# A streaming-encoder trunk on eight cores: the spans requested one unit sooner, and eight modulation tiles moved to the value stages

## Chip, cores and metric

One Trainium2 chip, eight cores, one program on each. The cores share nothing but the memory: each computes the output of its own 128 of the 1024 tokens, and for that it reads all weights. The time is device microseconds of the slowest core, the median of several runs.

## What is computed

The reference is a trunk of two layers, width 1024, 1024 tokens, all in float32. Both layers are modulated: a vector c gives shifts, scales and gates by `silu(c) @ ada_w + ada_b`.

```
c_act = silu(c)
for l in range(2):
    sh1, sc1, g1, sh2, sc2, g2 = split(c_act @ ada_w[l] + ada_b[l], 6)
    h = modulate(rmsnorm(x, norm_mix[l]), sh1, sc1)
    y = hgrn2_mixer(h, ...) if l == 0 else swa_sink_mixer(h, k_band, v_band, ...)
    x = x + g1 * y
    h = modulate(rmsnorm(x, norm_mlp[l]), sh2, sc2)
    x = x + g2 * (square(relu(h @ mlp_w1[l])) @ mlp_w2[l])
    if l == 0:
        k_band, v_band = shared_kv(x, c_act, ...)     # its own modulation, kv_ada_w
return rmsnorm(x, final_norm)
```

The first mixer is a gated linear recurrence: gates f, values i, queries q, output gates g, eight heads of 128, computed in chunks with sums of log f over spans of tokens. The second is attention in a window of 128 tokens with sinks, 16 query heads, 4 shared key heads.

## The kernel before

**Order.** The kernel is written by hand as five instruction streams, one for each engine, in program order, tied by semaphores. Stages in time: norm and first modulation; gates of the first group of four heads (`f0`), values of the first group (`i0`), gates and values of the second group (`f1`, `i1`), all for 1024 tokens; then only for the core's own 192 tokens: queries `q` with the span sums of log f, output gates `g`, scores and their merging, `out`, the first MLP `w1` and `w2`, keys and values `kv`; then for 128 tokens: attention queries `sq`, attention, `so`, and the second MLP `m1` and `m2`.

**Weights.** They come in 188 units of 128 x 1024 floats (512 KB). SyncE requests units in order; a raw unit goes into one of the slots of `raw`. ScalarE rounds it to float32r (`w_hi`, L543, called through `hi_upto`), VectorE makes the remainder (`w_lo`, L884, `lo_upto`), and TensorE uses both, three products for each. From unit `q` on `raw` has seven slots (`raw_slot`); until then four are used for weights and the last three (`LENT`) are lent to the modulation. The first unit that goes into a lent slot (units `q`+4, `q`+5 and `q`+6) waits for the last modulation tile of that slot, and since SyncE works in order, all that stands behind it waits too:

```
if raw_before(u) == 0 and u >= PARTS["q"]:
    last = max(t for t in range(ADA_BEFORE) if ada_slot(t) == ADA_SLOTS + raw_slot(u) - RAW_EARLY)
    eng.wait_ge(ada_done, last + 1)
```

**Modulation.** `c_act @ ada_w` is done on VectorE: 112 tiles of 128 x 1024, each a multiply with a sum over its 1024 columns (`ada_tile`, L891). GpSimd requests the tiles (L506, 512 KB each), into a ring of six slots before tile `ADA_BEFORE`, of three slots after it; each request waits for the reduction that used its slot. Where the reductions stand in VectorE's order is written in tables: `ADA_GATES` and `ADA_VALUES` (so many after each value tile n, in both groups), `ADA_QUERIES`, `ADA_W2` (after each of the eight product tiles of `w2`) and `ADA_Q1` (in the attention's queries, ahead of the scores' maxima, `maxima`, L1217).

**Spans.** `spans_in`, a matrix of zeros and ones (128 x 1472 floats), sums log f over spans of tokens. SyncE requests it (L480) when `kt_done` has reached 14: its place overlaps buffers that are used until then. ScalarE copies it to float32r (L688), after the key copies (L664, L665), and only then TensorE may start the first query tile and `span_sums`. VectorE makes the low parts of log f for them (`log_f_lo`, L1076).

**Around the gates.** VectorE computes log f and the keys' argument (L988, L992); ScalarE makes keys from it (`own_keys`, L613), and TensorE, after gate tile 5 of the second group, waits for them ahead of the first argument product (`args(1)`).

**Last units.** Twelve units at the end go to other places in one request each (`last_units`, L454), after all 112 reductions.

Of the kernel before, what the change touches and what calls it, by code (L numbers as in the profile page):

```python
# [21 lines left out]
KT = D // P  # L22
# [21 lines left out]
RAW, SPLIT = 7, 5  # L44
# [6 lines left out]
ADA_FIRST = 2 * KT  # L51

ADA_GATES, ADA_VALUES, ADA_QUERIES, ADA_W2, ADA_Q1 = (
    ((0, 3, 2), (12, 8, 3)), (1, 3, 3, 3, 4, 4, 4, 3), (0,) * KT, (3, 3, 2, 2, 2, 2, 0, 0), (2, 2))
ADA_BEFORE = ADA_TILES - sum(ADA_W2) - sum(ADA_Q1)
assert ADA_FIRST + sum(map(sum, ADA_GATES)) + 2 * sum(ADA_VALUES) + sum(ADA_QUERIES) == ADA_BEFORE

# [1 line left out]
RAW_EARLY = RAW - LENT  # L59


def ada_slot(t):
    return (t - ADA_FIRST) % (ADA_SLOTS + LENT) if t < ADA_BEFORE else (t - ADA_BEFORE) % ADA_SLOTS
# [24 lines left out]
PARTS = {}  # L88
# [13 lines left out]
def raw_slot(u):  # L102
    return u % RAW_EARLY if u < PARTS["q"] else (u - PARTS["q"]) % RAW
# [6 lines left out]
def raw_before(u):  # L110
    return max([v + 1 for v in range(u) if raw_slot(v) == raw_slot(u)], default=0)
# [27 lines left out]
def build(nc, xT, weights, ada, cbc_in, cols, consts_in, spans_in, masks_in, fin_in, out):  # L139
# [3 lines left out]
    with ctx:  # L143
# [204 lines left out]
        def raw_place(u):  # L348

            if u >= FIRST_EXTRA:  # L350
                i, at = extra_group(u)
                return extra_places[i][:, at, :]
            return raw[:, raw_slot(u), :]
# [8 lines left out]
        def wait(eng, s, v):  # L362

            if v > 0:
                eng.wait_ge(s, v)
# [42 lines left out]
        def ada_place(a):  # L408

            if a < 8:  # L410
                return ada_h[:, a, :]
            return {11: ada_z[:, 0, :], 12: ada_z[:, 1, :], 13: ada_lo[:, :],
                    14: sq_all[:, 1, :], 15: ada_hi[:, :]}.get(a, ada_ring(a))
# [17 lines left out]
        @block.sync  # L431
        def _(eng):

            def first_ada(a):
                eng.dma_start(ada_place(a), ada[a]).then_inc(first_in[a // 2], 16)

            def unit(u):

                wait(eng, lo_done, raw_before(u))
# [4 lines that stand above are left out]
                eng.dma_start(raw_place(u), weights[u]).then_inc(raw_in[raw_slot(u)], 16)  # L444

            def last_units():

                eng.wait_ge(pa_free, OWN_AT["kv"] + 4)
                eng.wait_ge(ada_done, ADA_TILES)
                u = FIRST_EXTRA  # L450
                for i, (place, n) in enumerate(zip(extra_places, EXTRA_GROUPS)):
                    if place in (raw_hq, raw_xq):
                        eng.wait_ge(q_ready, 2)
                    eng.dma_start(place[:, :, :], weights[u:u + n].rearrange("u p n -> p u n")).then_inc(extra_in[i], 16)  # L454
                    u += n

            for k in range(KT):
                eng.dma_start(x_all[:, k, :], xT[k]).then_inc(x_in[k], 16)  # L458
                if k == 5:
                    eng.dma_start(cact[:, 0, :], cbc_in).then_inc(tables_in, 16)  # L460
            eng.dma_start(vecs[:, :], cols).then_inc(cols_in, 16)
            for a in range(ADA_FIRST):
                if a == 6:
                    eng.dma_start(consts[:, :], consts_in).then_inc(const_in, 16)
                if a == 14:
                    eng.wait_ge(sums_done, 1)
                if a in (2, 4, 8, 12):
                    unit((2, 4, 8, 12).index(a))
                first_ada(a)
            for u in range(4, FIRST_EXTRA):  # L470
                if u == PARTS["so"] + RAW:
                    last_units()
                if u == 8:

                    eng.wait_ge(h_ready, KT)
                    eng.dma_start(stage[:, :], masks_in).then_inc(tables_in, 16)
                if u == PARTS["q"] + SPLIT:

                    wait(eng, kt_done, GROUPS * (TILES - 1))
                    eng.dma_start(spans_raw[:, :], spans_in).then_inc(tables_in, 16)  # L480
                unit(u)
            wait(eng, f_step, 6)
            eng.dma_start(out, y1[:, :]).then_inc(out_done, 16)
            eng.wait_ge(out_done, 16)
# [1347 lines left out]
```

## Time and profile before

| | |
|---|---|
| median of 3 runs | 770.93 us (769.87 to 788.24) |
| the profiled execution | 778.56 us |
| its span on the slowest core (core 2) | 776.7 us |
| spans of the eight cores | 755.9 to 776.7 us |
| TensorE busy | 661.1 us, 85% of the span |
| VectorE busy | 575.8 us, 74% |
| ScalarE busy | 405.7 us, 52% |
| GpSimd busy | 68.7 us, 9% |
| moved by DMA | 166.50 MB, mean 214 GB/s |

The profile is one execution of the program, with a trace for every core; the page is that of the slowest. "Idle before" an instruction is the time in which its engine did nothing ahead of it, and the arrow names what ended that. TensorE is abbreviated PE, its weight loads PEld, VectorE DVE, ScalarE ACT, GpSimd POOL and SyncE SP; a "q" behind a name is the queue in which an engine issues transfers.

### The profile page before, as it was taken

To read this page: it belongs to the slowest core of one execution; us is meant where nothing else is said; L and a number is where in the kernel's file an instruction comes from. 1 tells how busy PE (TensorE), PEld (TensorE's weight loads), DVE (VectorE), ACT (ScalarE), POOL (GpSimd) and SP (SyncE) were. 2 spreads that over 40 slices of the span, in tenths; PEclk is the share of its full clock that TensorE was granted. 3 is DMA by queue.
4 is the path that set the end of the run, shared out by engine and by line. 5 is a ranking of instruction groups with operands and counts; after the bars stand their busy time and mean duration, and the time that the engine had idled before them with its cause. 6 is when DMAs were issued, how large, how long until landed. Compare 5 with 4: busy or idle time off the path is not lost.

```text
span 776.7 us, 9583 instructions; the slowest of 8 cores (755.9 to 776.7 us)
## 1 busy us (share of the span) xinstructions
PE 661.1 (85%) x3520; PEld 565.6 (73%) x3520; DVE 575.8 (74%) x914; ACT 405.7 (52%) x602; POOL 68.7 (9%) x116
## 2 busy tenths in 40 slices
PE   3179688999999959887877999999969658699995
PEld 1068556788777859886777999999958447488784
DVE  1798259767888545696668899988867565799795
ACT  4564662133561248621555666654545645688772
POOL 0000002313213200000000000011100130000000
PEclk9679899999999989997978999999988769799998
DMA  8987065979759865340125577899983593599820
GB/s 256 331 277 242 14 212 172 322 279 328 247 168 306 321 229 168 131 133 32 29 70 160 162 221 234 226 295 331 325 320 109 152 387 89 177 326 359 292 115 27
DMA packets 45486, 166.50 MB, mean 214 GB/s; under 512 B 4944, under 2 KB 5072, under 8 KB 45440
## 3 DMA queue, kind: packets, MB, share of 16 engines
q1 hardware_dynamic: 31280, 114.24, 44.7%
q0 software_dynamic: 14160, 51.65, 20.2%
q8 instruction: 28, 0.46, 0.3%
q14 instruction: 18, 0.15, 0.1%
HBM read 165.35 MB, written 0.52 MB: 214 GB/s over the span
## 4 chain that ended last, share of the span: by engine, by line
PE 49%; issue 19%; DVE 15%; DMA 10%; ACT 4%; POOL 1%; SPq 1%; ACTq 0%; DVEq 0%; POOLq 0%
PE bank L1307 48%; DMA raw<-in_weights 6%; DMA ada_raw<-in_ada 4%; DVE w_lo L884 3%; DVE e_b L1028 2%; DVE ada_raw L891 1%; DMA spans_raw<-in_spans 1%; ACT w_hi L543 1%; POOL p_b L522 1%; DVE bank L992 1%; SPq L458 1%; DVE a_own L1062 1%; DVE xn L1145 0%; DVE lf_ring L988 0%; DVE hl L1141 0%
## 5 line engine op out<-in xcount | busy, mean ns | idle before, releaser
L884 DVE TENSOR_TENSOR w_lo<-raw,w_hi 128x1024 fp32r<-128x1024 f32 x176 | 211.3, 1220 | 49.5 <-ACT w_hi L543 47.2
L1307 PE MATMUL bank<-w_hi,h 128*128 128x512 f32 x640 | 205.9, 403 | 19.9 <-DVE h L428 16.0
L543 ACT ACTIVATE w_hi<-raw 128x1024 fp32r<-128x1024 f32 x176 | 184.3, 1056 | 52.0 <-PE bank L1307 25.9
L1307 PEld LDWEIGHTS bank<-w_hi,h 128*128 128x128 f32 x640 | 121.7, 193 | 49.6 <-issue 20.5
L1307 PE MATMUL bank<-w_lo,h 128*128 128x512 f32 x320 | 127.3, 398 | 0.0
L1307 PE MATMUL bank<-hl,w_hi 128*128 128x384 f32 x288 | 89.4, 380 | 9.2 <-DVE hl L1141 9.2
L891 DVE CUSTOM_DVE_ANT_0 ada_raw<-ada_raw,cact 128x1024 f32<-128x1024 f32 x60 | 72.1, 1222 | 17.5 <-DMA ada_raw<-in_ada 16.8
L1307 PE MATMUL bank<-hl,w_lo 128*128 128x192 f32 x288 | 74.7, 259 | 0.0
L1307 PE MATMUL bank<-hid,w_hi 128*128 128x384 f32 x256 | 72.9, 359 | 0.0
L1307 PEld LDWEIGHTS bank<-w_lo,h 128*128 128x128 f32 x320 | 61.5, 192 | 13.8
L1307 PEld LDWEIGHTS bank<-hl,w_hi 128*128 128x128 f32 x288 | 56.7, 197 | 11.2 <-issue 9.8
L1307 PE MATMUL bank<-hid,w_lo 128*128 128x192 f32 x256 | 64.1, 250 | 0.0
L506 POOL DMA_DIRECT2D ada_raw<-in_ada x57 | 30.8, 540 | 349.4 <-DVE ada_sum L891 349.4
L1307 PEld LDWEIGHTS bank<-hl,w_lo 128*128 128x128 f32 x288 | 58.1, 202 | 0.0
L658 ACT ACTIVATE t_b<-bank 128x192 f32<-128x192 f32 x68 | 22.5, 331 | 62.2 <-PE bank L1307 62.2
L891 DVE CUSTOM_DVE_ANT_0 raw<-raw,cact 128x1024 f32<-128x1024 f32 x39 | 46.6, 1222 | 7.4 <-DMA raw<-in_ada 7.2
L1307 PE MATMUL bank<-h,w_hi 128*128 128x384 f32 x128 | 40.8, 382 | 11.8 <-ACT spans L688 8.9
L1307 PEld LDWEIGHTS bank<-hid,w_lo 128*128 128x128 f32 x256 | 48.9, 191 | 0.0
L1307 PEld LDWEIGHTS bank<-hid,w_hi 128*128 128x128 f32 x256 | 48.1, 188 | 0.0
L647 ACT ACTIVATE v_ring<-bank 128x512 f32<-128x512 f32 x12 | 7.2, 597 | 65.1 <-PE bank L1307 65.1
L1307 PE MATMUL bank<-w_hi,hid 128*128 128x512 f32 x128 | 39.8, 392 | 1.5 <-DVE w_lo L884 1.5
L1307 PEld LDWEIGHTS bank<-h,w_hi 128*128 128x128 f32 x128 | 25.8, 201 | 13.0 <-issue 9.1
(236 smaller groups left out, 1043.5 us busy)
## 6 DMA issues: line engine op xcount, KB each, us to landing
raw<-in_weights SPq DMA_DIRECT2D x176, 512.0 KB, 5.7
ada_raw<-in_ada POOLq DMA_DIRECT2D x57, 512.0 KB, 7.7
raw<-in_ada POOLq DMA_DIRECT2D x39, 512.0 KB, 7.2
x_all<-in_xT SPq DMA_DIRECT2D x8, 512.0 KB, 10.4
ada_h<-in_ada SPq DMA_DIRECT2D x8, 512.0 KB, 18.1
raw_h<-in_weights SPq DMA_DIRECT2D x1, 2560.0 KB, 9.6
ada_raw<-in_ada SPq DMA_DIRECT2D x3, 512.0 KB, 17.8
ada_raw<-in_weights SPq DMA_DIRECT2D x1, 1536.0 KB, 13.0
```

Of the source, the lines that this page charges most:

```text
L458: eng.dma_start(x_all[:, k, :], xT[k]).then_inc(x_in[k], 16)
L506: eng.dma_start(ada_place(t), ada[t]).then_inc(ada_in[ada_slot(t)], 16)
L522: eng.tensor_tensor(p_b[:, m, :], p_b[:, m, :], stat[:, 7, m].rearrange("p (s o) -> p s o", o=1) .broadcast_to([P, 4, KEYS]), ALU.mult).th ...
L543: eng.activation(w_hi[:, v % SPLIT, :], raw_place(v), ACT.Copy).then_inc(hi_done, 1)
L647: eng.activation(value_tile(n, gc), value_bank(g, n), ACT.Copy).then_inc(v_done, 1)
L658: eng.activation(t_b[:, i % 2, :], product_bank(i)[:, OWN:2 * OWN], ACT.Copy).then_inc(pa_t, 1)
L884: eng.tensor_tensor(w_lo[:, v % SPLIT, :], raw_place(v), w_hi[:, v % SPLIT, :].bitcast(f32), ALU.subtract).then_inc(lo_done, 1)
L891: eng.tensor_tensor_reduce(out=ada_place(a), in0=ada_place(a), in1=cact[:, 0, :], scale=1.0, scalar=0.0, op0=ALU.mult, op1=ALU.add, accum_ ...
L992: eng.tensor_tensor(gate_bank(g, n), gate_bank(g, n), f, ALU.subtract).then_inc(lnk_done, 1)
L1028: ins = eng.tensor_tensor(spans4[:, :, :, side, :], spans4[:, :, :, side, :], src[:, :, :, side, :], ALU.mult)
L1062: eng.copy_predicated(a_own[:, m, :], mask_own(j).rearrange("p (o n) -> p o n", o=1) .broadcast_to([P, 4, P]), heads4(bank[so % 4], P)).th ...
L1307: return eng.matmul(o, a, b, start=start, stop=stop, skip_group_check=loose)
```

## The change

The request of the spans moves one unit ahead in SyncE's order: it stood behind unit `q`+4 (`SPLIT` is 5), and now stands ahead of it (`RAW_EARLY` is 4). Four modulation tiles more are reduced in each of the two value stages, four fewer in `w2` (its fifth and sixth product tile) and four fewer in the attention's queries, where none is left. `ADA_BEFORE`, the first tile that uses the short ring, follows from that: 102 instead of 94. With it move the slots of the ring, the waits of SyncE for the lent slots, and the place in GpSimd's order of `own_start` (the zeroing of `a_own` and `a_halo` and the request of `x`), which comes after the request of tile `ADA_BEFORE` + 2.

```
 ADA_GATES, ADA_VALUES, ADA_QUERIES, ADA_W2, ADA_Q1 = (
-    ((0, 3, 2), (12, 8, 3)), (1, 3, 3, 3, 4, 4, 4, 3), (0,) * KT, (3, 3, 2, 2, 2, 2, 0, 0), (2, 2))
+    ((0, 3, 2), (12, 8, 3)), (2, 4, 4, 4, 4, 4, 4, 3), (0,) * KT, (3, 3, 2, 2, 0, 0, 0, 0), (0, 0))
...
-                if u == PARTS["q"] + SPLIT:
+                if u == PARTS["q"] + RAW_EARLY:
 
                     wait(eng, kt_done, GROUPS * (TILES - 1))
                     eng.dma_start(spans_raw[:, :], spans_in).then_inc(tables_in, 16)
```

## Rows read from the trace of the kernel before

**Rows 1.** List of cores: span, mean granted clock.
```profile
core 2: 776.7 us, clock 0.920
core 5: 772.3 us, clock 0.929
```

**Rows 2.** Timeline, TensorE, cores 5 and 2 (start us, us; last: idle before).
```profile
285.00 0.66 PE L1307 MATMUL bank<-h,w_hi 128*128 128x384 f32 x1 [8.44 <-ACT spans L688]
284.51 0.66 PE L1307 MATMUL bank<-h,w_hi 128*128 128x384 f32 x1 [8.88 <-ACT spans L688]
```

**Rows 3.** Timeline of the spans, ScalarE of core 5, then core 2.
```profile
283.32 1.43 ACT L688 ACTIVATE spans<-spans_raw 128x1472 fp32r<-128x1472 f32 x1 [5.08 <-DMA spans_raw<-in_spans]
275.22 0.33 SPq L444 DMA_DIRECT2D raw<-in_weights  x1
275.59 0.43 SPq L480 DMA_DIRECT2D spans_raw<-in_spans  x1
282.82 1.43 ACT L688 ACTIVATE spans<-spans_raw 128x1472 fp32r<-128x1472 f32 x1 [5.52 <-DMA spans_raw<-in_spans]
```

**Rows 4.** Timeline, VectorE, core 2, second value stage.
```profile
246.86 1.22 DVE L891 CUSTOM_DVE_ANT_0 raw<-raw,cact 128x1024 f32<-128x1024 f32 x1 [0.37 <-DMA raw<-in_ada]
263.42 1.23 DVE L891 CUSTOM_DVE_ANT_0 ada_raw<-ada_raw,cact 128x1024 f32<-128x1024 f32 x1 [0.67 <-DMA ada_raw<-in_ada]
270.08 1.23 DVE L884 TENSOR_TENSOR w_lo<-raw,w_hi 128x1024 fp32r<-128x1024 f32 x1 [5.43 <-ACT w_hi L543]
273.97 1.22 DVE L891 CUSTOM_DVE_ANT_0 raw<-raw,cact 128x1024 f32<-128x1024 f32 x1
```

**Rows 5.** Timeline, end of w2, core 2; last row core 5.
```profile
572.39 1.06 ACT L543 ACTIVATE w_hi<-raw 128x1024 fp32r<-128x1024 f32 x1 [1.26 <-DMA raw<-in_weights]
575.88 0.59 PE L1307 MATMUL bank<-sq,consts 128*128 128x192 f32 x2 [2.64 <-ACT sq L743]
574.22 0.59 PE L1307 MATMUL bank<-sq,consts 128*128 128x192 f32 x2 [1.17 <-ACT sq L743]
```

**Rows 6.** Timeline, attention's beginning, core 2; last row core 5.
```profile
616.93 1.23 DVE L891 CUSTOM_DVE_ANT_0 ada_raw<-ada_raw,cact 128x1024 f32<-128x1024 f32 x1 [6.74 <-DMA ada_raw<-in_ada]
615.76 1.28 ACT L818 ACT_TABLE_LOAD   x1
620.79 1.49 ACT L818 ACTIVATE p_b<-p_b,stat 128x192 f32<-128x192 f32 x4 [3.74 <-DVE stat L1228]
616.25 1.49 ACT L818 ACTIVATE p_b<-p_b,stat 128x192 f32<-128x192 f32 x4 [0.86 <-DVE stat L1228]
```

**Rows 7.** Core 2: two stretches (busy times, PEclk, DMA share, GB/s), one timeline row.
```profile
278.00:280.00 2.00, 0.00 (x0) 0.00 (x0) 0.00 (x0) 0.00 (x0) 0.00 (x0) 1.00 1.06 330
280.00:282.00 2.00, 0.00 (x0) 0.00 (x0) 0.00 (x0) 0.00 (x0) 0.00 (x0) 0.69 0.98 400
288.28 1.52 PE L1307 MATMUL bank<-spans,lf_split 128*128 128x512 f32 x6
```

**Rows 8.** Core 2: two stretches, as in rows 7.
```profile
240.00:268.00 28.00, 28.00 (x133) 22.36 (x132) 19.94 (x37) 3.77 (x6) 9.15 (x17) 1.00 1.00 329
558.00:572.00 14.00, 14.00 (x100) 14.00 (x99) 7.93 (x10) 6.00 (x7) 0.60 (x2) 1.00 1.00 322
```

**Rows 9.** A stretch, a ScalarE and a TensorE row, core 5, then core 7.
```profile
164.00:172.00 8.00, 8.00 (x41) 6.72 (x40) 6.36 (x7) 5.22 (x6) 0.01 (x1) 1.00 0.59 183
197.33 1.09 ACT L613 ACTIVATE k<-bank 128x512 f32<-128x512 f32 x2
201.56 1.02 PE L1307 MATMUL bank<-lf,consts 128*128 128x512 f32 x2
164.00:172.00 8.00, 8.00 (x41) 6.74 (x40) 7.73 (x12) 3.41 (x5) 1.61 (x3) 1.00 0.89 264
194.27 1.16 ACT L613 ACTIVATE k<-bank 128x512 f32<-128x512 f32 x2
198.49 1.02 PE L1307 MATMUL bank<-lf,consts 128*128 128x512 f32 x2
```

## The prediction

> **What bounds the kernel now.** The reported time is that of the slowest core, so the list of cores comes first [rows 1]. The profiled execution took 778.56 us; its slowest core, core 2, spans 776.7 us, so 1.9 us lie around the span. The median of the runs is 770.93, and 769.0 of span is near what the second slowest, core 5, shows here (772.3). So I take core 5 as the usual slowest core, and core 2 as the core of this one profile. The busy shares of the page come next: TensorE is busy 85% of the span. Where TensorE has no gap, nothing done on another engine matters; where it has one, the row that names its releaser says what to follow. The view of waits and the timelines of TensorE show three gaps that the moved work may touch.
>
> First, the start of the stage of queries and gates: TensorE stands still for 8.44 us on core 5 and 8.88 on core 2, released by ScalarE's copy of the spans (L688) [rows 2]. That copy itself waits 5.08 and 5.52 us for the spans' DMA [rows 3]. On core 2 SyncE requests the spans at 275.59, right behind the raw unit of 275.22 [rows 3], because the unit ahead of them in its order goes into a lent slot and waits for the modulation of tile 91, the first of three that VectorE does only at 273.97, behind the three low halves of L884 [rows 4].
>
> Second, the end of the MLP's second half: ScalarE's last conversion ahead of the last product waited for its raw unit until 572.39, and TensorE, through with that product before, waited 2.64 us for the last square on core 2, 1.17 on core 5 [rows 5].
>
> Third, the attention's beginning: VectorE waits 6.74 us for a modulation tile on core 2 until 616.93, and the score sums stand behind it in VectorE's order. ScalarE's exponentials start at 620.79 after 3.74 us of waiting; on core 5 the same wait is 0.86 us [rows 6].
>
> **Part 1, the spans' request.** Ahead of unit q+4 instead of q+5, the request no longer stands behind the lent slot. What holds it then is its own wait, the 14th decayed key tile (made after value tile 3 of the second group, in the middle of the second value stage), and units q to q+3, whose slots were free long before. It takes 7.2 us from request to landing by the two times of [rows 3] (275.59 to 282.82, the copy starting as it lands). Requested before 260, it lands before 270, and ScalarE copies the spans as soon as its key copies are done (282.82 - 5.52 = 277.3). The gain is exactly ScalarE's wait: 5.08 us on core 5, 5.52 on core 2. The rest of the gap, 8.44 - 5.08 = 3.36 us, stays: key transposes, key copies, the copy of the spans.
>
> After the long gap TensorE runs at 1.2 GHz: on core 2 the granted clock was 1.00 until 280 and fell within 280 to 282, where its mean is 0.69 [rows 7]. The new restart on core 2 would be at 284.51 - 5.52 = 278.99, when the clock was still full. The first query tile takes 3.77 us, from 284.51 [rows 2] to the first span sum at 288.28 [rows 7], mostly at the low level; at twice the clock it would take 1.9 at the least. So this is worth 0 to 1.9 us; the clock may fall a little later instead. I take 1.0.
>
> **Part 2, what the value stages have to carry.** Eight tiles more, four in each: four reductions of 1.22 us on VectorE (4.9 us a stage) and, on the DMA, four fetches of 512 KB issued by GpSimd. The DMA decides: its share was 1.00 at 329 GB/s from 240 to 268, and ten consecutive tiles started between 246.86 and 263.42, so a fetch costs 1.66 us there, not 1.22 [rows 4, 8].
>
> Second value stage: four fetches and the spans (128 x 1472 x 4 bytes, 1.44 fetches) make 5.44 x 1.66 = 9.0 us. VectorE's idle time ahead of the low halves is 5.43 us [rows 4], so these begin 3.6 us late, at 273.7. Nobody on TensorE waits for the first of them (unit q+1) before the second query tile, not before 278.99 + 1.9 = 280.9. Then VectorE owes 3.6 us of low halves, 3.4 of three modulations and 0.8 for two low parts of log f: done at 281.5. The first span sum on TensorE comes between 278.99 + 1.9 = 280.9 and 278.99 + 3.8 = 282.8. Cost: 0 to 0.6 us, I take 0.3; without that cover each further microsecond of lateness costs one.
>
> The Trainium skill has a price for such a transfer on GpSimd's path ("DMA: Bandwidth & Descriptors", section on the anatomy of one DMA): about 2.0 us plus the bytes over 436,000 per us, 1.2 us of stream a tile; by it, an estimate from that page, the lateness would be 1.1 us instead of 3.6, and that stage would cost nothing. The trace disagrees: 1.66 us a tile with the queues full.
>
> First value stage: 4 x 1.66 = 6.6 us more of DMA. Behind them lie the four low halves and, with nothing but the DMA to hold them, 15 modulations and the gates of the second group. From 164 to 172 the DMA's share was 0.59 on core 5 and 0.89 on core 7 [rows 9]: 3.3 and 0.9 us of idle time that the extra fetches can use. So the gates' log f begins 6.6 - 3.3 = 3.3 us later on core 5, 5.7 on core 7. TensorE wants the keys made from it at 201.56 (core 5) and 198.49 (core 7), and they were ready at 198.42 and 195.43: 3.1 us of cover [rows 9]. The stall is 0.2 us on core 5, 2.6 on core 7.
>
> GpSimd's zeroing of the masks' targets moves behind the tile that waits for the 102nd reduction at the start of the own stage; its reader is the merging, after eight heads' tiles. Free. The last lent slots come free with tiles 97 to 99, near the time of before. Free.
>
> **Part 3, what the MLP's second half loses.** Four reductions fewer, and seven fetches instead of fourteen, since GpSimd runs three ahead; the DMA's share there was 1.00 to its end [rows 8]. VectorE and TensorE gain nothing inside it: TensorE is busy 14.00 of 14.00 us. But the raw units catch up: 7 x 1.66 = 11.6 us of transfers are gone, against the 1.26 us for which ScalarE still waited for the last raw unit [rows 5]. ScalarE's product copy follows TensorE at once, and the 2.64 us (core 2) or 1.17 us (core 5) of the last square vanish [rows 5].
>
> **Part 4, the attention.** Without four tiles there (four reductions and a wait of 6.74 us), the score sums start when the scores are ready. What is late next is ScalarE's table load for the exponential, 615.76 + 1.28 = 617.04. The gain is ScalarE's wait: 3.74 us on core 2, 0.86 on core 5 [rows 6]. The last units' six megabytes, requested when the last modulation is done, go out earlier by the time of those four tiles; nobody reads them before the MLP's last units, so hidden either way.
>
> **Sum.** Core 5: 5.1 + 1.0 + 1.2 + 0.9 - 0.3 - 0.2 = 7.7 us, 1.0%. Core 2: 5.5 + 1.0 + 2.6 + 3.7 - 0.3 = 12.5 us. In the profiled execution core 5 would then be the slowest, at 772.3 - 7.7 = 764.6 of span and 766.5 in all against 778.56; against the median it is 770.93 - 7.7 = **763.2 us**. A measurement of this kernel can tell about 2% (15.4 us) from no change.
>
> **Rivals.** (a) *The value stages give part of it back*, 20%: the cover is missed by 2 us in each stage on the core that is slowest, as core 7's 2.6 us shows possible: 763.2 + 4 = 767 us. For it: the DMA is full in both. Against it: VectorE has 5.4 us of idle time in the second one [rows 4]. (b) *More than forecast*, 13%: the usual slowest core has core 2's waits at the end of w2 and in the attention, and the stages after each gap keep the full clock: 1.4 + 2.8 us more and about 1 of clock: 758 us. (c) *The move doesn't do what it says*, 5%: the spans still land late, as their own wait or units q to q+3 hold SyncE; only parts 2 to 4 remain: 763.2 + 5.1 + 1.0 = 769 us. (d) *Slower*, 5%: one mechanism, VectorE's order in the value stages. Every fetch is paid in full, because the other cores fetch at the same time and the DMA's idle slots are none: 6.6 us ahead of the gates and 9.0 ahead of the own stage, with no cover. Then 763.2 + 15.1 = 778 us. It turns the sign once more than 8.2 of those 15.6 us (about half) are on TensorE's path. No row shows TensorE waiting there now, so it is unlikely. The forecast itself has 57%.
>
> **Range and chances.** From 756 (rival b, and the clock's 1.9 us in full at more than one place) to 770 (rivals a and c, and the 1 us by which the runs' median can shift: 769.87 to 770.93 lie below and at it). Faster by over 2% (below 755.5): 4%. Slower by over 2%: 1%. Within 2%: 95%.
>
> **What the profile after should show.** TensorE's gap ahead of the first query tile at 3.4 us, released by the copy of the spans, which has no DMA wait; the clock not lower than 1.00 before 280. VectorE's idle time ahead of the low halves gone in both value stages, reductions there back to back with waits for DMA. No wait of TensorE for the last square. No modulation between the last low half and the score sums, and exponentials right behind the table load. The sum is wrong if TensorE shows new gaps at the second group's argument products or at the first span sum, or if the early spans' DMA makes VectorE later than 4 us.

## The result, and the profile after

The median went from 771.80 to 764.08 us (10 runs each); the ratio is 0.9898, with a 95% interval of 0.9869 to 0.9928. So the kernel is faster by 1.0%, within the 2% at which the forecast drew its line, and 0.9 us from the 763.2 forecast. Measured again beside later experiments it gave 0.9885 (0.9858 to 0.9912). Ratios leave out the executions in which one half of the chip ran at a lower clock, so they aren't exactly the quotients of the medians.

The profiled execution took 761.73 us. Its list of cores, to set beside [rows 1]:

```profile
core 2: 757.3 us, clock 0.938
core 4: 753.2 us, clock 0.942
core 5: 759.9 us, clock 0.935
```

The timelines of TensorE on cores 5 and 4, where [rows 2] had 8.44 and 8.88 us:

```profile
276.23 0.66 PE L1307 MATMUL bank<-h,w_hi 128*128 128x384 f32 x1 [3.24 <-ACT spans L688]
272.56 0.41 PE L1307 MATMUL bank<-h,w_hi 128*128 128x384 f32 x1 [3.24 <-ACT spans L688]
```

The gap is 3.24 or 3.25 us on all eight cores. What stands behind it is the spans' path on core 5, the rows that answer to [rows 3]: SyncE's queue, then ScalarE.

```profile
245.59 0.33 SPq L480 DMA_DIRECT2D spans_raw<-in_spans  x1
268.12 29.51 SPq L444 DMA_DIRECT2D raw<-in_weights  x13
...
274.52 1.45 ACT L688 ACTIVATE spans<-spans_raw 128x1472 fp32r<-128x1472 f32 x1
```

The copy has no wait any more. But read the second row too: unit `q`+4 is requested at 268.12, and the last key transpose ends at 276.23 - 3.24 = 272.99, so the request is 4.9 us ahead of that end. In the kernel before the same request came only 0.4 us ahead of it, on every core. This is core 5 of the kernel before, VectorE with tile 91 and SyncE with unit `q`+4 behind it:

```profile
274.89 1.22 DVE L891 CUSTOM_DVE_ANT_0 raw<-raw,cact 128x1024 f32<-128x1024 f32 x1
276.15 0.33 SPq L444 DMA_DIRECT2D raw<-in_weights  x1
```

In all kernels of this document and on all cores, this request goes out 0.03 or 0.04 us after the end of the last modulation tile of the slot (91 here, 97 in the kernel after). The forecast had the lent slots come free "near the time of before". The experiments begin there.

ScalarE's first conversion and VectorE in the second value stage on core 5 (before, on another core: [rows 4]):

```profile
266.34 1.07 ACT L543 ACTIVATE w_hi<-raw 128x1024 fp32r<-128x1024 f32 x1 [1.75 <-PE bank L1307]
266.86 1.22 DVE L891 CUSTOM_DVE_ANT_0 raw<-raw,cact 128x1024 f32<-128x1024 f32 x1
269.45 1.22 DVE L891 CUSTOM_DVE_ANT_0 raw<-raw,cact 128x1024 f32<-128x1024 f32 x1 [1.35 <-DMA raw<-in_ada]
270.60 3.49 DVE L884 TENSOR_TENSOR w_lo<-raw,w_hi 128x1024 fp32r<-128x1024 f32 x3
```

The idle time ahead of the low halves is gone. Their first input, ScalarE's `w_hi` of 266.34, was ready at 267.41, so they are 3.2 us late, and no one waits for them. The row of 266.86 is tile 97, the one unit `q`+4 waits for.

At the end of `w2` on core 5 no TensorE row waits for a square; the next idle time is that of the norm, which was there before ([rows 5] for the old wait). In the attention (ScalarE, then VectorE; [rows 6]) the scores are read as soon as they exist, and the exponentials follow the table load without a wait:

```profile
562.52 2.79 PE L1307 MATMUL bank<-sq,consts 128*128 128x192 f32 x16
569.93 0.66 PE L1307 MATMUL bank<-hl,w_hi 128*128 128x384 f32 x1 [4.62 <-DVE hl L1141]
```
```profile
604.60 1.28 ACT L818 ACT_TABLE_LOAD   x1
605.89 1.49 ACT L818 ACTIVATE p_b<-p_b,stat 128x192 f32<-128x192 f32 x4
602.80 1.02 DVE L1217 SCALAR_TENSOR_TENSOR p_b<-bank,consts 128x384 f32<-128x384 f32 x2 [7.20 <-PE bank L1307]
```

TensorE's only new stall in the first value stage's wake is on core 5, ahead of the second group's argument product; [rows 9] had 3.1 us of cover there, and the forecast said 0.2:

```profile
197.93 1.10 PE L1307 MATMUL bank<-lf,consts 128*128 128x512 f32 x2 [0.41 <-ACT k L613]
```

Because every core has such timelines, the stages can be compared as means over the eight cores of one profiled execution (us, from the first matmul of one stage to that of the next; "to `q`" starts with the first gate product, "square" is the end of `w2` with its norm):

| kernel | to `q` | `q` to `w1` | square | attention | `m2` |
|---|---|---|---|---|---|
| before | 238.8 | 136.6 | 22.96 | 31.1 | 55.25 |
| after | 232.6 | 136.2 | 21.76 | 30.1 | 55.94 |
| after, again | 233.2 | 135.9 | 21.78 | 29.3 | 55.60 |

`w1`, `w2`, `kv` with the queries, `so` and `m1` differ by 0.2 us at most. The gap accounts for 4.7 of the 6.2 us of "to `q`" (8.0 to 3.2 on average); the other 1.4 stand ahead of it, up to the last key transpose, and were not forecast.

### The profile page after: what moved, and what is told of

Read it like the earlier page. It is cut to its first block, busy times and chain, and to the rows that moved or that the text cites. A ratio compares the mean times of both kernels' runs of the same rounds, so it can differ in the third digit from the quotient of the medians.

```text
span 759.9 us, 9583 instructions; the slowest of 8 cores (753.2 to 759.9 us)
## 1 busy us (share of the span) xinstructions
PE 656.3 (86%) x3520; PEld 561.5 (74%) x3520; DVE 575.5 (76%) x914; ACT 404.8 (53%) x602; POOL 68.7 (9%) x116
## 4 chain that ended last, share of the span: by engine, by line
PE 48%; issue 19%; DVE 16%; DMA 9%; ACT 4%; SPq 1%; POOL 1%; DVEq 0%; ACTq 0%; POOLq 0%
PE bank L1307 48%; DMA raw<-in_ada 6%; DMA raw<-in_weights 3%; DVE w_lo L884 2%; DVE raw L891 2%; DVE e_b L1028 2%; DVE ada_raw L891 1%; DVE bank L992 1%; POOL p_b L522 1%; SPq L458 1%; DVE a_own L1062 1%; DVE xn L1145 1%; DVE lf_ring L988 0%; PE bank L1580 0%; DVE later L977 0%
## 5 line engine op out<-in xcount | busy, mean ns | idle before, releaser
L1307 PE MATMUL bank<-w_hi,h 128*128 128x512 f32 x640 | 203.6, 400 | 18.6 <-DVE h L428 14.7
L891 DVE CUSTOM_DVE_ANT_0 ada_raw<-ada_raw,cact 128x1024 f32<-128x1024 f32 x57 | 68.8, 1222 | 19.9 <-DMA ada_raw<-in_ada 19.8
L891 DVE CUSTOM_DVE_ANT_0 raw<-raw,cact 128x1024 f32<-128x1024 f32 x42 | 50.7, 1223 | 7.7 <-DMA raw<-in_ada 7.3
L506 POOL DMA_DIRECT2D ada_raw<-in_ada x54 | 29.2, 541 | 289.7 <-DVE ada_sum L891 289.7
L1307 PE MATMUL bank<-h,w_lo 128*128 128x192 f32 x128 | 33.4, 261 | 0.0
```

The source lines that it names most:

```text
L506: eng.dma_start(ada_place(t), ada[t]).then_inc(ada_in[ada_slot(t)], 16)
L891: eng.tensor_tensor_reduce(out=ada_place(a), in0=ada_place(a), in1=cact[:, 0, :], scale=1.0, scalar=0.0, op0=ALU.mult, op1=ALU.add, accum_ ...
L1307: return eng.matmul(o, a, b, start=start, stop=stop, skip_group_check=loose)
```

## The experiments

All times are compared with the kernel before on the same chip. "Mean span" is the change of the mean of the eight cores' spans against it, which scatters less than the slowest core. The kernel before has a mean span of 764.1 us beside the first four kernels of the table, 762.2 beside the next four and 761.5 beside the last four, and 765.0 in the profiled execution of the stage table; so a stage mean set against that of a kernel of another group can hold a part that no edit made.

| kernel | median, us | before | ratio (95%) | mean span |
|---|---|---|---|---|
| spans only | 765.07 | 772.27 | 0.9903 (0.9874-0.9931) | -4.3 |
| tables only | 763.43 | 772.27 | 0.9883 (0.9852-0.9913) | -6.1 |
| spans + w2's four | 766.18 | 772.27 | 0.9917 (0.9888-0.9947) | -4.2 |
| spans + attention's four | 766.75 | 772.27 | 0.9929 (0.9903-0.9954) | -4.5 |
| after, wait later | 762.07 | 770.59 | 0.9892 (0.9864-0.9920) | -7.5 |
| attention's four, none behind | 759.97 | 770.59 | 0.9874 (0.9838-0.9909) | -6.6 |
| 32 tiles a stage | 773.15 | 770.59 | 1.0039 (1.0020-1.0058) | +4.1 |
| spans three units later | 775.12 | 770.59 | 1.0064 (1.0040-1.0088) | +6.7 |
| after, again | 759.86 | 768.43 | 0.9885 (0.9858-0.9912) | -5.9 |
| none behind + wait later | 758.19 | 768.43 | 0.9865 (0.9838-0.9892) | -8.0 |
| 29 tiles, none behind | 768.22 | 768.43 | 0.9960 (0.9935-0.9986) | -2.9 |
| order only | 763.75 | 768.43 | 0.9931 (0.9905-0.9957) | -3.4 |

### Each part alone

**Spans only.** The kernel before with

```
-                if u == PARTS["q"] + SPLIT:
+                if u == PARTS["q"] + RAW_EARLY:
```

> The kernel before with the spans requested ahead of unit q+4; all modulation tiles stay where they were. My theory (two gains that add up, 6.1 us of the spans and 1.6 net of the tiles): 771.8 - 6.1 = 765.7 us, ratio 0.992; TensorE's gap ahead of the first query tile 3.2 to 3.4 us; the wait for the last square at the end of w2 and the attention's wait for a modulation tile still there. Rival A (all of the gain is the spans'): the time of the kernel after, 764.1, ratio 0.990. Rival B (the spans give more, and the value stages of the kernel after give part back): 762 or less.

765.07: the theory's time within 1 us, though the interval holds rival A (0.990) too. The gap is 3.24 us on every core. But the wait at the end of `w2`, which [rows 5] show as 1.17 and 2.64, and which four cores had before, is now on all eight, 0.75 to 3.52 us. The longest, on core 4 (TensorE):

```profile
566.74 0.59 PE L1307 MATMUL bank<-sq,consts 128*128 128x192 f32 x2 [3.52 <-ACT sq L743]
```

The mean of that stage is 24.05 us, 1.1 more than before. So nearly a quarter of the spans' 4.7 us goes back at another place. It is tempting to read this as the gap's length: in 8 us the raw units get ahead of TensorE, in 3 they don't. The run with the order only, below, has the short gap without the longer wait, so the length alone is not it.

**Tables only.** The kernel after with the spans behind unit `q`+4 again.

```
-                if u == PARTS["q"] + RAW_EARLY:
+                if u == PARTS["q"] + SPLIT:
```

> The kernel after with the spans' request back behind unit q+4. Theory: the two parts overlap. With the new tables the tile for which unit q+4 waits is number 97, and it stands ahead of the low halves, not behind them; on core 5 of the kernel after it starts at 266.86. So the spans are requested near 268.5 even here, land near 276 by the 7.2 us of the kernel before, and the copy waits 1 to 2 us instead of 5.1: the gap is 4.5 to 5.5 us. With the 2.1 us of w2 and attention: 771.8 - 3.7 - 0.5 - 1.6 = 766 us, ratio 0.9925. Rival (the parts are independent): the gap stays at 8.4, and only 1.6 us are gained: 770 us, ratio 0.998.

763.43, as fast as both parts together. Independent parts (770) are ruled out: the upper end of the interval, 0.9913, is 765.6. SyncE's queue and ScalarE on core 2, where [rows 3] had 275.22, 275.59 and a wait of 5.52:

```profile
264.81 0.33 SPq L444 DMA_DIRECT2D raw<-in_weights  x1
265.18 0.43 SPq L480 DMA_DIRECT2D spans_raw<-in_spans  x1
...
274.92 1.43 ACT L688 ACTIVATE spans<-spans_raw 128x1472 fp32r<-128x1472 f32 x1 [2.03 <-DMA spans_raw<-in_spans]
```

The gap is 3.24 to 6.07 us, 4.6 on average. So with the new tables the line that was to advance the spans is worth 1.3 us of gap on average, not 5, and the times (0.9883 beside 0.9898 and 0.9885 with it) don't show even that.

**Order only.** Nothing moved between stages, the spans where they were; the three tiles behind the low halves now stand ahead of them.

```
-(1, 3, 3, 3, 4, 4, 4, 3)
+(1, 3, 4, 4, 4, 5, 4, 0)
```

> The kernel before, with nothing moved between stages and the spans' request where it was; only the three tiles behind the low halves of each value stage stand ahead of them now: (1, 3, 4, 4, 4, 5, 4, 0), sum 25. Theory: unit q+4 waits for tile 91, now ahead of the low halves; the spans behind it are requested about 5 us earlier and land in time or up to 2 us late: gap 3.2 to 5.5 us; the waits at the end of w2 stay (2.3 us on average in the run with the spans alone): 766 us, ratio 0.9925. Rival (tiles ahead delay the request as much as the low halves did, since the DMA sets their time): the gap stays above 7 us, 770.

0.9931, where 0.9925 was expected. On core 2 tile 91 now ends at 262.15 + 1.22 = 263.37, and the spans are requested at 263.78, 11.8 us earlier than in [rows 3]; its gap is the longest of the eight:

```profile
262.15 1.22 DVE L891 CUSTOM_DVE_ANT_0 raw<-raw,cact 128x1024 f32<-128x1024 f32 x1 [0.41 <-DMA raw<-in_ada]
263.41 0.33 SPq L444 DMA_DIRECT2D raw<-in_weights  x1
263.78 0.50 SPq L480 DMA_DIRECT2D spans_raw<-in_spans  x1
276.99 0.41 PE L1307 MATMUL bank<-h,w_hi 128*128 128x384 f32 x1 [3.98 <-ACT spans L688]
```

So the spans' wait of the kernel before was not one of the spans' place alone. It was that of tile 91 behind three low halves, with the spans behind the unit that waits for it; moving either removes it.

One expectation missed: the waits at the end of `w2` did not stay at 2.3 us. They are 0.56 us on average, against 0.99 in the kernel before and 2.01 with the spans alone, with the same fourteen modulation tiles fetched in `w2` by all three. The gap is as short here as with the spans alone, so a short gap doesn't by itself make the raw units late. What orders these means is how long ahead of TensorE's restart unit `q`+4 is requested: 3.7 us with the spans alone (wait 2.0), 8.4 before (1.0), 13.4 with the order only (0.6) and 14.6 with the spans three units later, the next run (0.5). Among the cores of the kernel before it does not hold (10.7 us and 1.73 of wait on core 7, 7.0 and none on core 4), so the cause is not shown.

**Spans three units later**, ahead of unit `q`+8, with the tables of before.

```
-                if u == PARTS["q"] + SPLIT:
+                if u == PARTS["q"] + SPLIT + 3:
```

> The kernel before with the spans requested three raw units later (ahead of unit q+8). Theory: three transfers of 1.6 us go ahead, the spans land 4.8 us later, the gap is 13 us, and each microsecond of it is one of the time: 776.6 us, ratio 1.006. Rival (a longer gap also costs clock behind it, as the prediction took 1.0 us for 5): 778 us. Rival (a longer gap fills the buffers of the other engines, so part of it comes back): under 774.

The gap is 13.1 to 16.1 us, 14.2 on average against 8.0, and the way to `q` is 6.0 us longer on average: the landing moved by more than three transfers, and a microsecond of gap is about one of time, with nothing on top for the clock (136.5 us in the stage behind it, as before's 136.6). The slowest core lost 0.64%, 4.9 us. The second rival's 774 would be a ratio of 1.003, below the interval. The first one's 778 (1.008) is still inside it; against it stands only the stage behind the gap, which shows no cost of the clock.

### Half moves, and the lent slot

**w2's four tiles, or the attention's four**, moved to the value stages, spans early, both with 27 tiles a stage and `ADA_BEFORE` 98:

```
-(1, 3, 3, 3, 4, 4, 4, 3), (0,) * KT, (3, 3, 2, 2, 2, 2, 0, 0), (2, 2))
+(1, 3, 3, 4, 4, 4, 4, 4), (0,) * KT, (3, 3, 2, 2, 0, 0, 0, 0), (2, 2))
```
```
+(1, 3, 3, 4, 4, 4, 4, 4), (0,) * KT, (3, 3, 2, 2, 2, 2, 0, 0), (0, 0))
```

> The spans early as in the kernel after, four tiles moved from w2 to the value stages (two in each), the attention keeps its four. Theory: the time of the run with the spans alone less 1.2 us: 764.5; the wait for the last square gone, a wait of VectorE for a modulation tile in the attention kept or shortened, exponentials 0 to 3.7 us behind the table load. Rival (tiles at the end of w2 cost nothing, since the wait is taken up by the norm behind it): the same time as with the spans alone.

> The spans early, the attention's four tiles moved to the value stages (two in each), w2 keeps its tiles. Theory: the run with the spans alone less 0.9 us: 764.8; exponentials right behind the table load on every core, the wait for the last square (1.2 to 2.6 us) still there. Rival (the attention's wait was that of a disturbed core only, core 2 of the profiled execution): no difference in the time from the spans alone, and the exponentials' wait is below 1 us on most cores with the spans alone.

Both missed: ratios of 0.9917 and 0.9929, no faster than the spans alone (0.9903) and behind all eight tiles (0.9898, 0.9885). In both the square stage is 21.8 us and no core waits for a square. For the attention's four tiles this was not expected: `w2` keeps its tiles there, and "the wait for the last square (1.2 to 2.6 us) still there" missed. GpSimd requests three tiles ahead, so without the attention's tiles three fetches are gone from `w2` as well: it has eleven instead of fourteen, ten with its own four moved, seven in the kernel after. Either half is enough to end this wait. Core 4 of the second kernel, where the run with the spans alone has 3.52 us ahead of the last two:

```profile
566.03 2.79 PE L1307 MATMUL bank<-sq,consts 128*128 128x192 f32 x16
```

The second kernel has no wait of the exponentials and the first one 0.2 to 1.6 us on every core; but with the spans alone they waited less than 1 us on six of eight cores, as the rival in the second expectation says, and its time is not shorter either. Each of the two brought a new wait ahead of a span sum among the first query tiles. Core 6 of the first: VectorE's last tile, SyncE's request, ScalarE, TensorE.

```profile
278.08 1.22 DVE L891 CUSTOM_DVE_ANT_0 raw<-raw,cact 128x1024 f32<-128x1024 f32 x1
279.34 2.20 SPq L444 DMA_DIRECT2D raw<-in_weights  x4
...
288.97 1.06 ACT L543 ACTIVATE w_hi<-raw 128x1024 fp32r<-128x1024 f32 x1 [5.22 <-DMA raw<-in_weights]
293.57 2.79 PE L1307 MATMUL bank<-spans,lf_split 128*128 128x512 f32 x6 [2.92 <-DVE lf_split L1076]
```

With 98 tiles ahead of the short ring, the last one in the lent slot of unit `q`+4 is tile 97, the very last, the fourth behind the low halves. The unit is requested at 279.34, 3.2 us after the last transpose. TensorE waits 1.1 to 3.7 us at this place on six cores of the first kernel and five of the second; the stage from `q` to `w1` is 138.4 and 137.5 us.

**The same 27 tiles, none behind the low halves.** The table of the second half move, with the same sum:

```
-(1, 3, 3, 4, 4, 4, 4, 4)
+(2, 3, 4, 4, 5, 5, 4, 0)
```

> The run with the attention's four tiles moved (two tiles more in each value stage), with another table for the value stages: (2, 3, 4, 4, 5, 5, 4, 0), the same sum of 27, but no tile behind the low halves. Theory (the position of the lent slot's last tile): with 98 tiles ahead of the short ring, unit q+4 waits for tile 97, the very last; here it stands ahead of the low halves, so unit q+4 is requested before 271 instead of 271.6 to 279.3, TensorE's waits of 1.1 to 3.7 us in the queries, which came with the half moves, are gone, and the time is that of the kernel after, 764, against 766.8. Rival (the half moves are slower by the load of VectorE, which is the same here, or because all tiles ahead make the low halves late): 767 or more, with a wait for w_lo ahead of the second query tile.

759.97, none of these waits on any core, `q` to `w1` in 136.0 us. Unit `q`+4 is requested at 269.16 on core 6 (277.82 in the half move):

```profile
269.16 1.90 SPq L444 DMA_DIRECT2D raw<-in_weights  x2
```

Same number of tiles, same stages, 0.9874 against 0.9929, which is 4.2 us. Four tiles changed their place, and tile 97 is the one for which the unit waits. The two intervals just touch (0.9903 to 0.9909), and the stage with the vanished waits accounts for 1.5 us; so the mechanism is shown by the rows, the full 4.2 us are not all assigned. The kernel moves four tiles fewer than the kernel after and is not slower than it (0.9874 beside 0.9898 and 0.9885, the intervals overlap).

### Where the cover ends

**32 tiles in each value stage**, and **29 with none behind the low halves** (against the kernel after):

```
-(2, 4, 4, 4, 4, 4, 4, 3), (0,) * KT, (3, 3, 2, 2, 0, 0, 0, 0), (0, 0))
+(2, 4, 5, 5, 5, 5, 4, 2), (0,) * KT, (2, 2, 0, 0, 0, 0, 0, 0), (0, 0))
```
```
+(2, 4, 4, 5, 5, 5, 4, 0), (0,) * KT, (3, 3, 2, 2, 0, 0, 0, 0), (0, 0))
```

> The kernel after with three tiles more in each value stage (32 instead of 29; two and two left in w2). Theory: no cover is left in the first value stage on the slowest core; 3 x 1.66 = 5.0 us of DMA later, less some 1.5 in the second stage: TensorE waits about 5 us ahead of the argument products of the second group on core 5, 1 to 4 on the others; 769 to 770 us. Rival (the DMA had idle time left elsewhere, 120 to 130, and takes the fetches there): the wait is under 2 us and the time within 766.

> The kernel after with the same 29 tiles in each value stage, but none behind the low halves. Theory: what the first value stage can take is counted ahead of the low halves: with 26 (the kernel after) TensorE had no wait for w_lo at 165 to 170, with 27 one core of 1.5 us, with 30 waits of 2.7 to 4.6 us on seven cores. So 29 give 1.5 to 3.5 us there on most cores, and 766 to 767 us. Rival (the number of tiles in the stage counts, not their place): no wait for w_lo, and the time of the kernel after or less, 762 to 764.

Three tiles more a stage turn the sign: 1.0039, slower than before (773.15 us, where 769 to 770 was expected; the rival's 766 is out). The 29 tiles ahead of the low halves cost 0.9960 where the kernel after has 0.9898 and 0.9885, so their place counts, and that rival falls too; the wait is 0.6 to 5.1 us on the eight cores. For the 32 tiles the place was not the one expected, the argument products. TensorE waits first for the low halves of the second group's gates, 1.0 to 4.6 us, on all eight cores, and in the second stage ahead of the first span sum, 1.1 to 3.4 us on six. Core 2 of the 32-tile kernel; last row, core 4 of the other:

```profile
169.03 1.22 PE L1307 MATMUL bank<-w_hi,h 128*128 128x512 f32 x2 [4.62 <-DVE w_lo L884]
287.81 2.79 PE L1307 MATMUL bank<-spans,lf_split 128*128 128x512 f32 x6 [2.20 <-DVE lf_split L1076]
```
```profile
170.55 1.22 PE L1307 MATMUL bank<-w_hi,h 128*128 128x512 f32 x2 [5.11 <-DVE w_lo L884]
```

Counted by the tiles ahead of the low halves in the first stage, the mean wait there is at most 0.1 with 26 (the kernel after), at most 0.2 with 27, 2.5 with 29 and 3.25 with 30: the cover ends at 27 or 28 (28 wasn't run), and behind it a tile costs about 1 us. The kernel after stands one or two tiles short of the edge.

The Trainium skill ("DMA: Bandwidth & Descriptors", section on the anatomy of one DMA) makes a tile's stream 1.2 us by the estimate given above, where [rows 4] had a spacing of 1.66. The 1 us of these kernels is nearer to the page, but a reduction on VectorE takes 1.22 as well, so no run here tells which of the two sets it.

### The rest of the gap

**TensorE's wait for the spans' copy moved** behind the first query tile, whose operands it doesn't touch, in the kernel after and in the 27-tile version:

```
-            eng.wait_ge(spans_done, 1)
             for hd in range(HEADS):
                 query_gate(hd)
                 if hd == 0:
+                    eng.wait_ge(spans_done, 1)
```

> The kernel after, but TensorE waits for the copy of the spans ahead of the first span sum, not ahead of the first query tile, whose operands don't include it. Theory: the 3.24 us gap is the last piece of the spans' wait; TensorE starts the query tile right behind the key transposes and then waits for the low part of log f, which is there some 4.5 us after the transposes' end. The gap of 3.24 us goes, a wait of 1 to 3 us ahead of the first span sum comes; 2 us of gain, 762 us, ratio 0.987. Rival (the two query products at full clock only shift the wait, since VectorE's three modulations behind the low halves set the first span sum): no change, 764.

> Two versions in one: 27 tiles in each value stage, all ahead of the low halves, and TensorE's wait for the spans' copy moved behind the first query tile. Theory: with no modulation behind the low halves VectorE makes the low part of log f as soon as ScalarE has the high part, so the wait ahead of the first span sum is 0.5 to 1.5 us, not 1.65 to 2.8 as with the kernel after, and 2 to 2.5 us are gained over the 27-tile version: 758 us, ratio 0.984. Rival (the low halves set the first span sum, since VectorE does them later): the wait stays near 2 to 3 us, 760 us.

> The kernel after, unchanged, on the chip of the next three, so that they can be compared with it. Its first comparison gave 0.9898, so 763 to 765 us against a before near 771. If the version with 27 tiles ahead of the low halves and none behind is really the better one, this one stays 2 to 4 us behind it; if the difference was one of the chip or the hour, both give about the same ratio.

On the clock neither met its number: 0.9892 with the kernel after, where 0.987 was expected and the kernel after itself has 0.9898 and 0.9885, and 0.9865 with the 27-tile version, where 0.984 was expected and that version has 0.9874. A gain of the slowest core is not shown. The traces show what happened. In both the gap of 3.24 is gone and a shorter one stands ahead of the first span sum: 1.64 to 2.77 us in the first, 1.64 or 1.65 on all cores in the second, since VectorE then waits for ScalarE alone (the high part of log f stands behind the copy of the spans). Core 4 of the second:

```profile
276.63 1.57 PE L1307 MATMUL bank<-spans,lf_split 128*128 128x512 f32 x6 [1.64 <-DVE lf_split L1076]
```

The expected 0.5 to 1.5 was a little low. From the first gate product to `w1`, gap and new wait together, the mean is 367.1 us in the first (368.8 and 369.2 in the two profiles of the kernel after) and 366.5 in the second (369.2 in the 27-tile version): 1.9 and 2.7 us gained. Part of it comes back in the attention: its mean is 31.6 us in the second, 28.9 in the same tables without the later wait. These are stretches of core 4 with the later wait, then without, and the columns are those of [rows 7]:

```profile
608.00:614.00 6.00, 4.71 (x32) 3.83 (x30) 3.89 (x9) 3.09 (x10) 2.36 (x1) 0.74 1.00 332
614.00:620.00 6.00, 4.19 (x24) 3.49 (x24) 2.62 (x5) 3.03 (x10) 2.35 (x1) 0.72 0.73 244
```
```profile
608.00:614.00 6.00, 4.61 (x32) 3.73 (x30) 3.95 (x8) 3.15 (x10) 2.36 (x1) 0.75 0.99 316
614.00:620.00 6.00, 2.87 (x26) 2.39 (x27) 3.84 (x9) 3.36 (x9) 2.92 (x2) 1.00 0.81 241
```

From 560 to 614.5 both cores do the same at the same times within 0.1 us; then the granted clock is 0.72 in one and 1.00 in the other, and the attention takes 31.9 us in one and 29.0 in the other. It was long on 11 of the 16 cores of the two kernels with the later wait, on 4 of the 24 of the kernel after (both profiles) and the 27-tile version. Whether the later wait brings it, and how, stays open.

The kernel with both edits has the lowest ratio of all, 0.9865; its interval (to 0.9892) overlaps with that of the kernel after beside it, whose mean span is 2.1 us longer. Repeated beside it, the kernel after came out at 0.9885: the 27-tile version's lead over it is not established.

## Why the prediction was right, and where it was not

The total was right: 763.2 forecast, 764.08 measured; 7.7 us of gain, 7.7 by the medians and 7.9 by the ratio. So were the signs of all four places, but not the account of what removes what, and that the sum agrees so closely is in part luck: the clock's term was too large by 0.6, and 1.4 and -0.7 us came at two places that the sum doesn't have.

- **The spans' wait, 5.1 us: right in size.** 5.08 on core 5, 4.7 on average, left a gap of 3.24 where 3.36 was worked out, and the dose in the other direction has a slope of about one.
- **Its cause: wrong.** The step "The last lent slots come free with tiles 97 to 99, near the time of before. Free." failed. Tile 97 stands ahead of the low halves, tile 91 stood behind them; unit `q`+4 comes 4.5 us earlier relative to TensorE on core 5, and the spans would come earlier with it if their line still stood behind that unit. The forecast gave the tables 1.6 us net and the spans 6.1; alone they gave 6.1 and 4.3 us of mean span, together 5.9. Rival (c), a move that doesn't do what it says, was priced at 769 as if only the spans' place could remove their wait; with the move left out the kernel runs at 763.4.
- **The clock after the gap, 1.0 us: too much.** The stage from `q` to `w1` became 0.4 us shorter, 0.7 in the repetition. The step took the fall to stay near 280. It moved with the gap: on core 5 the clock was 0.97 in 274 to 276 and 0.50 in 276 to 278, on core 4 it was 1.00 until 274 and 0.51 in the next stretch. What was forecast as "not lower than 1.00 before 280" is refuted.
- **The end of `w2`, 1.2 us: right, as a difference to before** (22.96 to 21.76), and the fetches in `w2` are seven instead of fourteen, as counted. But three or four fewer are enough to end the wait, and with the order alone it is 0.56 us on average instead of 0.99. Beside the early spans the tiles are worth 2.3, since that wait is 1.1 longer there.
- **The attention, 0.9 us: right in size.** 1.0 on average, 1.8 in the repetition, which holds the clock's level in that stage too. The exponentials' wait itself was 0.7 us on average before (3.74, 0.86 and 0.85 on three cores, none on five), and they wait on no core after.
- **The value stages, 0.5 us: right.** 0.41 us on one core (0.2 forecast) in the first, nothing in the second, with low halves 3.2 us late on core 5 instead of 3.6. On core 7, where 2.6 us were worked out, there is no stall at all. Rival (a) didn't happen. But the first to stop TensorE when more is added are the low halves of the first stage, which the forecast had not looked at; rival (d)'s mechanism, VectorE's order in the value stages, does exist and turns the sign between 29 and 32 tiles a stage.
- **Not forecast:** from the first gate product to the last key transpose the mean went from 230.8 to 229.4 us (230.0 in the repetition, 230.8 with the spans alone, 229.8 with the order alone). And `m2` takes 55.94 us instead of 55.25 (55.60 in the repetition). TensorE waits there 1.5 us for a low half on every core, before as after; further waits of about 0.5 us stand on three cores after, which makes 0.2 of the 0.7 us. It is 55.90 with the spans alone too, and 55.45 with the attention's tiles moved; no experiment isolates either.

## What to carry to other kernels

When a table moves the boundary of a ring of buffers, look up which item is the last in each slot that is handed over, and where it stands in the order of the engine that frees it: three tiles placed ahead of a few others, one of them the slot's last, brought 3.4 of the 5.9 us of mean span that the whole change brings. Don't add the prices of two edits that remove the same wait; ask of each what is left if the other is made alone. And when a gap is closed, look at the next stage with a full DMA: a wait there grew by 1.0 us when only the spans came earlier, and not when the weights' requests came earlier with them.

## What was not expected of the hardware

The same stretch of the attention, with the same instructions at the same times within 0.1 us, ran at a granted clock of 0.72 in one kernel and 1.00 in another on the same core, for 2.9 us of difference, with nothing between 560 us and that stretch in the two traces to tell them apart. After a gap the first matmul took 0.66 us on all eight cores of the kernel before (1.2 GHz) and 0.41 on five of the kernel after (2.4 GHz), and yet on core 4 of these the clock fell 1.5 us later. A gap of 14 us cost the stage behind it no more than one of 8 (136.5 and 136.6 us).
